# A decoder block's mixer in another order of tiles, with the last step of two layer norms behind the next tile's sum

## The edit

It has four parts. (1) The mixer's order: two convolution tiles (`cc`) and a `cb` tile come before each of the four scan quarters, the rotations back follow pairs of gate units (`gc`), and nine gate units come before the first scan output. (2) The convolution's tile gets two tiles of history in front, which ScalarE writes, so that each of its two remaining taps is one VectorE instruction over the whole tile in place of two; all `su` and `ut` copies are ScalarE's. (3) The layer norm is split in `ln_sum` and `ln_out`; at the mixer's output and in the embedding `ln_out` of tile s-1 comes after `ln_sum` of tile s. (4) In the embedding the gate matmuls (`pg`) run one tile ahead of the products (`pe`), and TensorE waits for the embedding's data only before the first `pe`. The buffers that move are left out below.

```diff
 def mixer_order():
...
-    out += [("cc", 1, 0), ("e", 0), ("cc", 1, 1), ("e", 1), ("cb", 0, 0), ("e", 2), ("cb", 0, 1), ("e", 3)]
-    out += cc(2) + cb(1) + cc(3) + cb(2) + cb(3) + gc[:5]
-    out += [("y", 0), gc[5], ("y", 1), gc[6], ("y", 2), gc[7], ("y", 3), gc[8], ("st", 0), gc[9], ("st", 1), gc[10]]
-    out += [("st", 2), ("st", 3), gc[11]]
+    out += cc(1) + cb(0) + [("e", 0)] + cc(2) + cb(1) + [("e", 1)] + cc(3) + cb(2) + [("e", 2)] + cb(3) + [("e", 3)]
+    out += gc[:9] + [("y", 0), gc[9], ("y", 1), ("y", 2), gc[10], ("y", 3), ("st", 0), ("st", 1), gc[11]]
+    out += [("st", 2), ("st", 3)]
...
 def psum_order():
...
-        out += [(k, m, s) for s in range(8) for k in ("pg", "pe")]
+        out += [("pg", m, 0)]
+        for s in range(8):
+            out += [("pg", m, s + 1)] * (s < 7) + [("pe", m, s)]
...
     def pe_program(pe):
...
         def ple(m):
             sl = [weights(("pg", m, 0)), weights(("pg", m, 1))]
-            pe.wait_ge(s_p, 16 * (m + 1))
-            pe.wait_ge(s_wpi, 16 * (m + 1))
-            for s in range(8):
+
+            def gate(s):
                 wait_freed(pe, ("t", m, 3, s))
...
+            gate(0)
+            for s in range(8):
+                if s < 7:
+                    gate(s + 1)
+                if s == 0:
+                    pe.wait_ge(s_p, 16 * (m + 1))
+                    pe.wait_ge(s_wpi, 16 * (m + 1))
                 key = ("pe", m, s)
...
     def act_program(act):
...
-                if kind == "su" and key[1] % 2 == 0:
+                if kind == "su":
...
-                        act.activation(out=ZZ[ct % 2], in_=VV[ct % 2][:, :, 1:129], func=AF.Identity,
+                        v = VV[ct % 2]
+                        act.activation(out=v[:, 0:2, 1:128], in_=v[:, 8:10, 0:127], func=AF.Copy)
+                        act.activation(out=v[:, 0:2, 0], in_=VH[:, m, ct, :], func=AF.Copy)
+                        if m == 0:
+                            act.activation(out=VH[:, 1, ct, :], in_=v[:, 8:10, 127], func=AF.Copy).then_inc(s_a, 1)
+                            act.wait_ge(s_a, ct + 1)
+                        act.activation(out=ZZ[ct % 2], in_=v[:, 2:10, :], func=AF.Identity,
                                        bias=CW[:, ct, 3:4], scale=CW[:, ct, 2:3]).then_inc(s_z0, 1)
-                elif kind == "ut" and key[1] % 2 == 0:
+                elif kind == "ut":
...
                 square(m, 1, s, ("mo", m, s))
                 if s > 1:
                     evac_t(m, 2, s - 2)
-                cast(m, 1, s)
+                if s > 0:
+                    cast(m, 1, s - 1)
+            cast(m, 1, 7)
...
         def ple(m):
-            for s in range(8):
+            def gate(s):
                 key = ("pg", m, s)
...
+            gate(0)
+            for s in range(8):
+                if s < 7:
+                    gate(s + 1)
                 square(m, 3, s, None)
...
     def dve_program(dve):
...
-        def ln(m, l, s, src, src_key, scal, eps):
+        def ln_sum(m, l, s, src, src_key, scal, eps):
...
                                      op0=ALU.mult, op1=ALU.subtract).then_inc(s_var, 1)
+
+        def ln_out(m, l, s):
+
+            n = tile_no(m, l, s)
             dve.wait_ge(s_rstd, n + 1)
...
         def conv(m, ct):
...
-            cp(v[:, :, 0], VH[:, ct, :])
             dve.wait_ge(s_z0, 4 * m + ct + 1)
-            w1, w0 = CW[:, ct, 1:2], CW[:, ct, 0:1]
-            for o, i, w in ((z[:, 1:8, :], v[:, 0:7, 1:129], w1), (z[:, 0, :], v[:, 7, 0:128], w1),
-                            (z[:, 2:8, :], v[:, 0:6, 1:129], w0), (z[:, 0:2, :], v[:, 6:8, 0:128], w0)):
-                chain(dve.scalar_tensor_tensor(out=o, in0=i, scalar=w, in1=o, op0=ALU.mult, op1=ALU.add))
-            cp(VH[:, ct, :], v[:, :, 128])
+            for r, k in ((1, 1), (0, 0)):
+                chain(dve.scalar_tensor_tensor(out=z, in0=v[:, r:r + 8, :], scalar=CW[:, ct, k:k + 1], in1=z,
+                                               op0=ALU.mult, op1=ALU.add))
 
         def mixer(m):
...
-                if kind == "su" and key[1] % 2 == 1:
-                    full(dve, full_key)
-                    free(dve.tensor_copy(SU4[:, :, key[1], :], b0.rearrange("p (g j) -> p g j", g=32)), full_key)
...
                 elif kind == "e":
                     rotate_in(m, key[1])
-                    if key[1] == 1:
-                        conv(m, 1)
                 elif kind == "cb":
                     ct, th = key[1:]
+                    if ct == 0 and th == 0:
+                        conv(m, 0)
...
-                    if (ct, th) in ((1, 0), (1, 1), (2, 0), (2, 1)):
-                        rotate_out(m, 2 * ct - 2 + th)
-                    if (ct, th) == (1, 1):
-                        conv(m, 2)
-                    if (ct, th) == (2, 0):
-                        conv(m, 3)
-                    if (ct, th) == (3, 0):
-                        carry(m)
+                    if th == 1 and ct < 3:
+                        conv(m, ct + 1)
                 elif kind == "gc":
...
+                    if ft < 4 and th == 1:
+                        rotate_out(m, ft)
+                    if ft == 3 and th == 1:
+                        carry(m)
...
             for s in range(8):
-                ln(m, 1, s, pair(("mo", m, s)), ("mo", m, s), 4 * ALPHA, EPS16)
+                ln_sum(m, 1, s, pair(("mo", m, s)), ("mo", m, s), 4 * ALPHA, EPS16)
+                if s > 0:
+                    ln_out(m, 1, s - 1)
+            ln_out(m, 1, 7)
 
         def ple(m):
...
-                ln(m, 3, s, EEp[s % 2], None, ALPHA, EPS1)
+                ln_sum(m, 3, s, EEp[s % 2], None, ALPHA, EPS1)
+                if s > 0:
+                    ln_out(m, 3, s - 1)
+            ln_out(m, 3, 7)
```

More of the change, by code:

```diff
@@ L205, in build_program @@
     CW = misc([4, 4])
-    VH = misc([4, 8])
+    VH = misc([2, 4, 2])
     SC = misc([16, 2])
@@ L213, in build_program @@
     HALFPI = misc([1])
-    VV1o = mo
+    ZZ1o = mo
     SM = misc([22, 16])
     PW = misc([2, 16, 9])
-    mo = VV1o + 4160
+    mo = ZZ1o + 4160
     TO = mo
@@ L241, in build_program @@
     CBZ = view(R1o + 64 * KB, BF16, [4, 1024])
-    VV = [view(R1o + 72 * KB, F32, [8, 129]), view(VV1o, F32, [8, 129])]
-    ZZ = [view(R1o + 72 * KB + 4160 + 4 * KB * i, F32, [8, 128]) for i in range(2)]
+    VV = [view(R1o + 72 * KB + 5 * KB * i, F32, [10, 128]) for i in range(2)]
+    ZZ = [view(R1o + 82 * KB, F32, [8, 128]), view(ZZ1o, F32, [8, 128])]
     M1 = [view(R1o + o * KB, F32, [1024]) for o in (16, 20, 72, 76, 80, 84)]
@@ L252, in build_program @@
     EEp = [view(R1o + 12 * KB + 4 * KB * i, F32, [1024]) for i in range(2)]
-    T_LN = [view(TO, F32, [1024])] * 3 + [view(R1o + 20 * KB, F32, [1024])]
+    T0 = view(TO, F32, [1024])
+    T_LN = [[T0, T0], [T0, view(R1o + 16 * KB, F32, [1024])], [T0, T0],
+            [view(R1o + 20 * KB, F32, [1024]), view(R1o + 28 * KB, F32, [1024])]]
     PSALL = es.enter_context(nc.psum_tensor("psall", [128, 4096], F32))
@@ L854, in cp @@
             chain(dve.tensor_copy(o, a))
-        def ln(m, l, s, src, src_key, scal, eps):
+        def ln_sum(m, l, s, src, src_key, scal, eps):
             n = tile_no(m, l, s)
             st = LNS[n % 2]
+            t = T_LN[l][s % 2]
             if l == 0:
@@ L875, in ln @@
                 dve.wait_ge(s_gb, 32 * (n // 8 + 1))
-            chain(dve.scalar_tensor_tensor(out=T_LN[l], in0=X[:, s, :], scalar=st[:, 1:2], in1=GB[:, 0, :], op0=ALU.add,
+            chain(dve.scalar_tensor_tensor(out=t, in0=X[:, s, :], scalar=st[:, 1:2], in1=GB[:, 0, :], op0=ALU.add,
                                            op1=ALU.mult))
@@ L880, in ln @@
                                      op0=ALU.mult, op1=ALU.subtract).then_inc(s_var, 1)
+        def ln_out(m, l, s):
+            n = tile_no(m, l, s)
             dve.wait_ge(s_rstd, n + 1)
-            dve.scalar_tensor_tensor(out=X[:, s, :], in0=T_LN[l], scalar=st[:, 5:6], in1=GB[:, 1, :], op0=ALU.mult,
-                                     op1=ALU.add).then_inc(s_y, 1)
+            dve.scalar_tensor_tensor(out=X[:, s, :], in0=T_LN[l][s % 2], scalar=LNS[n % 2][:, 5:6], in1=GB[:, 1, :],
+                                     op0=ALU.mult, op1=ALU.add).then_inc(s_y, 1)
         def prologue():
@@ L1058, in ffn @@
             for s in range(8):
-                ln(m, 2 * st, s, pair(("o", m, st, s)), ("o", m, st, s), 2 * ALPHA, EPS4)
+                ln_sum(m, 2 * st, s, pair(("o", m, st, s)), ("o", m, st, s), 2 * ALPHA, EPS4)
+                ln_out(m, 2 * st, s)
         def rotate_in(m, q):
@@ L1119, in mixer @@
                 b0, b1 = bank(full_key, 0), bank(full_key, 1)
-                if kind == "su" and key[1] % 2 == 1:
-                    full(dve, full_key)
-                    free(dve.tensor_copy(SU4[:, :, key[1], :], b0.rearrange("p (g j) -> p g j", g=32)), full_key)
-                elif kind == "cc":
+                if kind == "cc":
                     ct, th = key[1:]
@@ L1126, in mixer @@
```

(6 more changed lines are left out.)

## The program it belongs to

```python
def token_mixer(h, ...):
    cb, cc, ch, su, g_conv, g_ssm = split(h @ w_in)          # 512, 512, 512, 512, 1024, 1024 columns
    z = causal_depthwise_conv(cc * ch, conv_w, conv_b)       # 3 taps along the sequence, 512 channels
    y_conv = (cb * z) @ conv_w_out
    s = gelu(s5_scan(su, ...))                               # 32 groups of 16 channels, 64 complex states each
    ga, gb = split(s @ w_glu)
    y_ssm = ga * sigmoid(gb)
    merged = sigmoid(g_conv) * y_conv + sigmoid(g_ssm) * y_ssm
    return merged @ w_out

x = layer_norm(ALPHA * x + 0.5 * swiglu(x, ffn1))
x = layer_norm(ALPHA * x + token_mixer(x))
x = layer_norm(ALPHA * x + 0.5 * swiglu(x, ffn2))
e = (p @ ple_w_in) * sigmoid(x @ ple_w_gate)
x = layer_norm(ALPHA * x + e)
```

## Baseline

| | before |
|---|---|
| median of 3 runs, us | 1704.73 (1704.31 to 1704.89) |
| profiled execution: time, us | 1703.55 |
| profiled execution: span of the slowest core, us | 1702.5 |
| spans of the 8 cores, us | 1689.0 to 1702.5 |
| granted TensorE clock, share of full, 8 cores | 0.935 to 0.939 |
| TensorE matmuls busy | 1462.2 us, 86% |
| VectorE busy | 731.5 us, 43% |
| ScalarE busy | 408.6 us, 24% |
| GpSimd busy | 90.1 us, 5% |

### One profiled run, no edit

How to read it: one execution, slowest core, us unless ns; L and a number is a source line. 1 busy time by engine, 2 the same in 40 slices (tenths; PEclk the granted TensorE clock), 3 DMA queues, 4 the chain that set the end, 5 groups by cost and what they waited for, 6 DMA issues and landing times.

```text
span 1702.5 us, 19799 instructions; the slowest of 8 cores (1689.0 to 1702.5 us)
## 1 busy us (share of the span) xinstructions
PE 1462.2 (86%) x7136; PEld 669.1 (39%) x7136; DVE 731.5 (43%) x1224; ACT 408.6 (24%) x574; POOL 90.1 (5%) x168
## 2 busy tenths in 40 slices
PE   4998978867997899997749999976699969999964
PEld 1444434323443344443314444432244434444421
DVE  1686334583357221143551213438625642113437
ACT  2113123111324211123221112321032341112322
POOL 1000000000001000000000000000000000000000
PEclk9999989977999899998879999988799989999977
DMA  8985612203722478401489662031154208660022
GB/s 137 141 159 94 153 37 74 44 1 62 118 50 50 82 126 137 85 5 24 112 192 175 122 108 48 1 100 19 38 99 87 57 25 144 111 114 16 1 67 82
DMA packets 29679, 140.26 MB, mean 82 GB/s; under 512 B 2832, under 2 KB 11024, under 8 KB 18832
## 3 DMA queue, kind: packets, MB, share of 16 engines
q0 software_dynamic: 17696, 106.96, 37.0%
q1 hardware_dynamic: 11888, 32.03, 5.6%
HBM read 235.45 MB, written 10.49 MB: 144 GB/s over the span
## 4 chain that ended last, share of the span: by engine, by line
PE 66%; DVE 20%; issue 5%; DMA 5%; POOL 1%; ACT 1%; DVEq 1%; SPq 0%; POOLq 0%; ACTq 0%
PE psall L476 30%; PE psall L494 17%; DVE arena L845 6%; PE psall L582 4%; PE psall L615 3%; DVE arena L876 3%; DVE arena L863 3%; DMA arena<-x_t 2%; PE psall L532 2%; PE psall L584 2%; PE psall L620 2%; PE psall L624 2%; DVE arena L1078 1%; PE psall L541 1%; DMA arena<-ple_w_in 1%
## 5 line engine op out<-in xcount | busy, mean ns | idle before, releaser
L476 PE MATMUL psall<-arena 128*128 128x512 bf16 x2816 | 619.5, 383 | 50.8 <-DMA arena<-ffn_w_in 22.4
L476 PEld LDWEIGHTS psall<-arena 128*128 128x128 bf16 x2816 | 276.5, 99 | 389.6 <-issue 65.7
L1052 DVE TENSOR_TENSOR arena<-arena,psall 128x512 bf16<-128x512 f32 x176 | 120.9, 687 | 443.4 <-ACT arena L734 426.0
L494 PE MATMUL psall<-arena 128*128 128x512 bf16 x1408 | 309.9, 381 | 0.0
L734 ACT ACTIVATE arena<-psall 128x512 f32<-128x512 f32 x176 | 105.1, 597 | 489.7 <-PE psall L476 445.2
L494 PEld LDWEIGHTS psall<-arena 128*128 128x128 bf16 x1408 | 137.1, 98 | 161.7 <-issue 1.9
L686 ACT ACTIVATE arena<-arena 128x1024 bf16<-128x1024 f32 x64 | 67.6, 1057 | 249.8 <-DVE arena L863 248.0
L863 DVE SCALAR_TENSOR_TENSOR arena<-arena,psall 128x1024 f32<-128x1024 f32 x48 | 58.5, 1219 | 151.7 <-PE psall L494 150.6
L845 DVE TENSOR_TENSOR arena<-arena 128x16 f32<-128x16 f32 (+8 forms) x188 | 98.6, 525 | 20.5 <-ACT arena L729 2.8
L882 DVE SCALAR_TENSOR_TENSOR arena<-arena 128x1024 f32<-128x1024 f32 x64 | 82.2, 1285 | 51.1 <-POOL arena L378 51.1
L459 PE MATMUL psall<-arena 128*128 128x128 bf16 x384 | 32.9, 236 | 71.8 <-ACT arena L691 71.8
(11 more groups left out here) (117 smaller groups left out, 974.0 us busy)
## 6 DMA issues: line engine op xcount, KB each, us to landing
arena<-ffn_w_in POOLq DMA_DIRECT2D x44, 1024.0 KB, 10.6
arena<-ffn_w_out POOLq DMA_DIRECT2D x8, 1536.0 KB, 20.0
arena<-ffn_w_out POOLq DMA_DIRECT2D x8, 1280.0 KB, 17.4
arena<-x SPq DMA_DIRECT2D x16, 512.0 KB, 9.0
arena<-mix_w_g_ssm POOLq DMA_DIRECT2D x8, 1024.0 KB, 9.4
out<-arena SPq DMA_DIRECT2D x16, 512.0 KB, 2.8
arena<-mix_w_g_conv POOLq DMA_DIRECT2D x8, 768.0 KB, 7.3
arena<-x_t POOLq DMA_DIRECT2D x4, 1024.0 KB, 13.1
```

The lines of the kernel that those rows point to most:

```text
L476: ins = pe.matmul(bank(key, h), lhsT=w[:, k, 256 * h + fl * 128:256 * h + fl * 128 + 128], rhs=XT[:, k, th * 512:(th + 1) * 512], start=k ...
L494: ins = pe.matmul(bank(key, h), lhsT=H[:, k, s * 128:(s + 1) * 128], rhs=WOUT[:, k, h * 512:(h + 1) * 512], start=k == 0, stop=k == NF - 1)
L1052: free(dve.tensor_tensor(H[:, f, th * 512:(th + 1) * 512], TMPA[u % 2], bank(key, 1), ALU.mult), key)
```

## Timing with the edit

Run time went down by 4.2%.

| | before | after |
|---|---|---|
| median, us | 1704.81 | 1632.8 (1629.45 to 1635.43, 4 runs) |
| after over before | | 0.9575 (95% interval 0.9556 to 0.9595) |
| profiled execution: span of the slowest core, us | 1702.5 | 1630.5 |
| granted TensorE clock, 8 cores | 0.935 to 0.939 | 0.955 to 0.956 |
| VectorE busy, us | 731.5 | 716.2 |

The kernel became 72 us faster. In some executions here, of experiment 1 in all but the profiled one, the cores of a die ran at a lower clock; those are left out, and experiment 1 has one time and no interval (in its other executions the slowest core of the undisturbed die took 1667.3 to 1671.4 us).

What follows compares the result with a forecast made beforehand. The prediction took VectorE to pace the mixer and the normalisation after it. Its terms 52 + 16 + 12 + 6 + 4, written as about 88, were taken as 82 us, giving 1,622 us, range 1,600 to 1,655.

Steps and rivals of the forecast that it cites:

- VectorE paces the stage: Mixer and following normalisation: VectorE, not TensorE, sets the pace; TensorE idles 29.5 us before first projections, 22.9 before gate matmuls.
- The mixer's 26 us a block: Mixer: scans end about 20 us later, other VectorE work done or hidden, last transposed tile 26 us earlier; 52 us.
- The embedding's gates ahead of the wait for its weights, 8 us a block: Embedding: first gate tile, 6.3 us of matmul then sigmoid, moved ahead of the weights' wait saves about 8 us a block.
- The split layer norm in the embedding, 6 us a block: Embedding: the wait for GpSimd, 0.80 us a tile, goes behind the next tile's sum, saving 6 us a block.
- The second block's input, 4 us earlier on top: Embedding: the second block's input load starts earlier too, saving another 4 us.
- The split layer norm at the mixer's output, 3 us a block: Mixer's output: GpSimd wait goes behind the next tile's sum; 3 us a block, limited by a new loop.
- a new loop of cast, transposes and next square: Mixer's output: these steps now form a loop almost as long as VectorE's own, where 3 us a block is saved.
- The way to slower: Mixer: TensorE, idle once each scan quarter, stays at low clock and the new loop lengthens output tiles; 1,712 us, chance 0.03.

Runs made afterwards that it cites:

- experiment 1: The kernel before with only the rotations back and carry moved behind the first eight gate units, nine gate units before the first scan output: 1670.8 us.

## Looking back

### Why the prediction was right, and where its terms were off

The forecast was 1,622 us (range 1,600 to 1,655), 82 us less than before; measured were 1632.8 us, 72 less.

**What made the kernel faster.** The main cause is where the rotations back stand, four of them with the carry, 19.7 us of VectorE's work a block (4 x 4.65 + 1.1). Before, they ran ahead of the last convolution products, for which the first gate matmul waits; TensorE ran out of other work meanwhile (it waited 11.4 us for the last product). Now they run behind the gate matmuls, a stretch of 49 us in which TensorE never stops and VectorE had had only 8.77 us of work. With this part alone, and the nine gate units ahead of the scan outputs that go with it, the kernel before took 1670.8 us, 33.7 us less; with this part alone undone the changed kernel took 1661.8 us, 29.0 us more.

**The rest of the mixer.** The order of tiles is worth 15.4 us (two convolution tiles and two products stand ahead of each of the first three scan quarters, two products alone ahead of the fourth): with the old order up to the gates the changed kernel took 1648.2 us. From the first scan projection to the first scan gate the first block took 152.4 us before, 137.3 with the rotations back moved, 137.8 with everything changed but the tile order, and 130.9 with everything. So the lighter convolution and the copies moved to ScalarE show no gain of their own in the old order; whether they have one in the new order was not tried.

**VectorE paces the stage: right.** The prediction put the limit on VectorE, for which TensorE waited 26.1 of the 29.5 us before the convolution's projections and all 22.9 us before the gate matmuls. The time fell where VectorE's work in front of the first gate matmul fell, from 71.73 to 41.50 us. TensorE idled 33.4 us of that stretch before and 16.3 after, and its granted clock was 0.83 before and 0.92 after; what the clock gave by itself no run shows.

**The mixer's 26 us a block: too large.** The forecast laid out VectorE's work in the new order: its scans would end about 20 us later, nearly all its other work would then be done or hidden, and the last transposed tile of the scan's output would come 26 us earlier. The scans did end 19.7 us later (381.8 us for 362.1). The step that failed is the last one: the last two transposed tiles came 18.9 and 19.7 us earlier, and the first scan gate, which before had one more gate unit between, 21.4 and 22.3. The stretch from the first gate matmul to the first scan gate is TensorE's own, 49.0 us before and 49.4 after, and did not shrink; the gain is just how much earlier the first gate matmul comes (103.3 to 81.5 us after the first scan projection). Starting VectorE's convolution earlier did not help (1633.5 us), nor did another order of the scan outputs (median 1632.8 us). How long that stretch is goes with TensorE's granted clock, for it does the same matmuls in all runs: 46.6 us at 0.96 (changed kernel with the old tile order), 49.0 at 0.92 (before), 49.4 at 0.90 (after), 52.5 at 0.85 (second block, with the convolution started earlier).

**The embedding's gates ahead of the wait for its weights, 8 us a block: about right.** From the last feed-forward scaling to the first embedding product took 22.5 us before and 12.7 after in the first block, 19.4 and 13.9 in the second. With the gates back behind the wait the changed kernel took 11 us more, over both blocks.

**The split layer norm in the embedding, 6 us a block: right.** The wait for GpSimd was to go behind the next tile's sum. Tiles came every 6.87 us before and every 6.02 after, 6.8 us over eight tiles (0.85 x 8), and kept 6.02 with the gates not ahead.

**The second block's input, 4 us earlier on top: wrong.** The load was issued 15.0 us sooner after the feed-forward (54.3 us for 69.3), but this is no further gain: 9.7 us of it are the gates' earlier start and 6.3 us the shorter way from the first tile's sum to the seventh's, less about 0.9 us because GpSimd issues the load behind a power that now takes 1.49 us instead of 0.55. On the slowest core the load then took 17.53 us to land instead of 13.32, and 4.2 us of the gain went there. On the seven other cores it took 12.5 to 14.6 us (before, on all eight, 11.7 to 14.0), so that the long landing is that of a single core. Single cores of other runs with the same embedding show it too (up to 17.6 us); what makes it long is open. So the first block's embedding gave 10.9 us where 18 had been put down (8 + 6 + 4).

**The split layer norm at the mixer's output, 3 us a block: right on the whole.** Measured were 1.5 and 3.2 us; in the first block one tile's matmuls took 5.30 us instead of 3.62, at half the clock (504.6 to 508.0 us). The prediction saw a new loop of cast, transposes and next square; the trace shows it going on through the next output matmul, which TensorE takes only after the transposes. The timeline there, after:

```profile
514.39 1.06 ACT L701 ACTIVATE arena<-arena 128x1024 bf16<-128x1024 f32 x1 [1.79 <-DVE arena L911]
...
515.69 0.61 PE L462 MATMUL psall<-arena 128*128 128x128 bf16 x8 [2.76 <-ACT arena L701]
...
516.14 3.62 PE L638 MATMUL psall<-arena 128*128 128x512 bf16 x16
...
519.87 1.22 DVE L888 SCALAR_TENSOR_TENSOR arena<-arena,psall 128x1024 f32<-128x1024 f32 x1 [0.82 <-PE psall L638]
```

The cast (514.39) releases the transposes (515.69), the output matmuls of a later tile come behind them (516.14), and VectorE's sum of that tile waits 0.82 us for them. This happens at every second tile.

**The sum itself.** The terms 52 + 16 + 12 + 6 + 4 make 90, not the 88 that was written. Measured were 43.7 for the mixer, 4.7 for its output's norm and 23.6 for the embedding against 52, 6 and 32: each of the three has the right sign, and the two large ones are some 8 us short.

**The way to slower.** The 1,712 us given for it came without a sum. It needed a TensorE that stays at the low clock through the mixer. The opposite came: a granted clock of 0.92 instead of 0.83 up to the first gate matmul.

### What to carry to other kernels

Look for the work of the limiting engine that nobody waits for yet, and put it behind the instruction that starts a long stretch of another engine; a stretch in which TensorE is busy all the time and VectorE a sixth of it is where to put it. Estimate the gain as how much earlier that stretch starts, and count the stretch itself at its full length. A load that is issued earlier because the work ahead of it got shorter is that same gain, not a second one, and it counts by its landing; compare that landing on all cores before you explain it.

### What the runs showed of the hardware

GpSimd's power on a 128x1 operand took 0.55 us in every one of its 64 executions before; after, it took up to 1.50. The instructions of its line (count; least, median and largest ns), before:

```profile
L378 POOL TENSOR_TENSOR arena<-arena x64: 547/548/563, 220.4 to 1697.8; 128x1 f32<-128x1 f32 x64
```

and after, where two lines of the timeline show a long one:

```profile
L381 POOL TENSOR_TENSOR arena<-arena x64: 547/559/1503, 219.6 to 1624.9; 128x1 f32<-128x1 f32 x64
```

```profile
517.76 1.28 DVE L911 SCALAR_TENSOR_TENSOR arena<-arena 128x1024 f32<-128x1024 f32 x1
517.96 1.49 POOL L381 TENSOR_TENSOR arena<-arena 128x1 f32<-128x1 f32 x1 [4.57 <-DVE arena L904]
```

It starts 0.20 us into VectorE's last scaling and ends 0.41 us after it, as if it had waited for it. The Trainium skill, "SBUF — State Buffer", section "Who interferes with whom", says that a VectorE instruction with two SBUF inputs contends with a GpSimd instruction that reads SBUF, and calls such contention, over a pair of ports that both engines share, "an exclusive lock". By that rule the trace agrees: the scaling reads two SBUF tensors, and the power is 0.94 us longer beside it (1.49 for 0.55). The split layer norm itself causes this overlap. It costs little, since the next tile's sum hides the power, save in two places: behind the last tile VectorE waits about 0.5 us for it, and the load of the next block's input, which GpSimd issues right behind a power (828.63, the load at 830.08), starts about 0.9 us later.

TensorE's granted clock fell to half, its level of 1.2 GHz, from 408.9 to 415.9 us of the changed kernel, with no idle time of TensorE in the rows: the third scan output, of small matmuls (128x128 and 64x128), and then a gate unit ran there, and the second scan output just before, 405.4 to 408.4 us, had still run at the full clock.

```profile
405.40:408.80 3.40, 3.40 (x28) 1.76 (x26) 1.80 (x7) 3.06 (x5) 0.53 (x1) 1.00 0.36 72
408.90:412.50 3.60, 3.60 (x21) 1.52 (x21) 0.47 (x1) 0.79 (x2) 0.00 (x0) 0.52 1.08 187
412.50:415.90 3.40, 3.40 (x10) 1.20 (x9) 0.00 (x0) 1.08 (x2) 0.00 (x0) 0.50 0.97 159
```

These are lines of the view by stretches (the last three numbers: granted clock, DMA share, GB/s). The kernel before, with a gate unit between all scan outputs, shows it too, for the gate unit behind the first of them:

```profile
415.30:418.70 3.40, 3.40 (x9) 1.22 (x8) 0.00 (x0) 2.33 (x3) 0.00 (x0) 0.50 0.89 183
```

From there to the end of the stretch, with three more scan outputs, its clock was full. With a gate unit between all scan outputs the changed kernel's clock fell as well, so the cause is open.
